# The modulation's sums by rows move from the MLP to the delta net's projection, with one load of each weight half for both rows

**Profiler page.** The page is one execution under the profiler, slowest core; times in us unless marked ns, Lnnn a source line. Parts: engine busy times, 40 slices in busy tenths (PEclk is TensorE's granted clock), DMA queues, the critical chain, the costliest instruction groups (busy, mean ns, idle before and its releaser), DMA issues. The chain is left out here.

```text
span 2855.7 us, 34545 instructions
## 1 busy us (share of the span) xinstructions
PE 2708.4 (95%) x14564; PEld 2138.3 (75%) x14564; DVE 1418.6 (50%) x1717; ACT 957.4 (34%) x1366; POOL 132.4 (5%) x225
## 2 busy tenths in 40 slices
PE   7999998899999989999999999998999999999998
PEld 6867776666767766778888888887777778877777
DVE  3165553344143156954434334234647689962854
ACT  3142122243122345543423323124455721223231
POOL 0003210000000000100000101000000000000000
PEclk9989999999999999999999999999999999999999
DMA  3123321100111112642322323113211121112341
GB/s 122 38 77 65 57 50 45 59 31 31 48 63 59 48 41 93 220 169 74 92 93 89 111 89 103 60 45 125 75 51 37 59 67 59 52 45 104 107 162 52
DMA packets 69973, 218.87 MB, mean 77 GB/s; under 512 B 8776, under 2 KB 13672, under 8 KB 69824
## 3 DMA queue, kind: packets, MB, share of 16 engines
q1 hardware_dynamic: 52416, 157.14, 16.8%
q0 software_dynamic: 17408, 59.58, 7.2%
HBM read 180.98 MB, written 35.72 MB: 76 GB/s over the span
## 5 line engine op out<-in xcount | busy, mean ns | idle before, releaser
L280 PE MATMUL psum<-mixer_in,weights_parts 128*128 128x512 f32 x3168 | 737.7, 394 | 15.0 <-PEq L183 11.3
L280 PEld LDWEIGHTS psum<-mixer_in,weights_parts 128*128 128x128 f32 x3168 | 596.7, 189 | 147.9 <-issue 13.5
L450 PE MATMUL psum<-hidden,weights_parts 128*128 128x512 f32 x1536 | 416.2, 420 | 18.1 <-ACT early_gate L474 7.6
L450 PEld LDWEIGHTS psum<-hidden,weights_parts 128*128 128x128 f32 x1536 | 293.2, 197 | 96.6 <-issue 24.0
L247 DVE TENSOR_TENSOR weights_parts<-weights_raw,weights_parts 128x1024 fp32r<-128x1024 f32 (+2 forms) x165 | 174.7, 1059 | 317.0 <-ACT weights_parts L231 316.9
L280 PE MATMUL psum<-mlp_in,weights_parts 128*128 128x512 f32 x1440 | 330.4, 391 | 0.5 <-DVE weights_parts L247 0.5
L280 PEld LDWEIGHTS psum<-mlp_in,weights_parts 128*128 128x128 f32 x1440 | 270.4, 188 | 60.0 <-DVE weights_parts L247 0.9
L280 PE MATMUL psum<-hidden,weights_parts 128*128 128x512 f32 x1104 | 253.7, 392 | 5.5 <-PEq L855 2.8
L280 PEld LDWEIGHTS psum<-hidden,weights_parts 128*128 128x128 f32 x1104 | 207.0, 188 | 52.0 <-issue 6.9
L231 ACT CAST weights_parts<-weights_raw 128x1024 fp32r<-128x1024 f32 (+2 forms) x165 | 151.0, 915 | 217.0 <-PE psum L280 187.5
L3649 DVE SCALAR_TENSOR_TENSOR y<-y,vectors 128x1009 f32<-128x1009 f32 (+14 forms) x120 | 153.1, 1276 | 3.3
(11 more groups left out here) (511 smaller groups left out, 3437.8 us busy)
## 6 DMA issues: line engine op xcount, KB each, us to landing
weights_raw<-in_w_in SPq DMA_DIRECT2D x69, 512.0 KB, 3.6
weights_raw<-in_w_mlp SPq DMA_DIRECT2D x56, 512.0 KB, 3.6
mod_weights<-in_mod_w POOLq DMA_DIRECT2D x80, 256.0 KB, 3.6
weights_raw<-in_w_gate SPq DMA_DIRECT2D x32, 512.0 KB, 3.8
gate_scratch<-early_gate SPq DMA_DIRECT2D x64, 256.0 KB, 2.0
gate<-gate_scratch POOLq DMA_DIRECT2D x32, 512.0 KB, 3.9
weights_raw<-in_w_out SPq DMA_DIRECT2D x12, 512.0 KB, 4.3
x_tokens<-in_x SPq DMA_DIRECT2D x8, 512.0 KB, 8.3
```

The source lines that it names most:

```text
L280: mm = nc.tensor.matmul(c.psum[:, bank + h, 0:cols], c.parts[:, s, wp, at], moving(k, xp, h), start=(n < halves), stop=(n >= halves * (3 * ...
L450: mm = nc.tensor.matmul(c.psum[:, bank, :], c.parts[:, s, wp, at], self.hidden[:, k, xp, h * HALF:(h + 1) * HALF], start=(k == 0 and n == ...
```

**Old kernel.**

- median of 3 executions: 2850.76 us (2850.18 to 2862.35)
- profiled execution, span of the core: 2855.7 us, mean granted TensorE clock 0.979
- TensorE busy, products: 2708.4 us, 95% of the span
- VectorE busy: 1418.6 us, 50%
- ScalarE busy: 957.4 us, 34%
- GpSimd busy: 132.4 us, 5%
- DMA, mean over the span: 77 GB/s; GpSimd's queue moved 59.58 MB
- delta net's projection, products: 51.8 to 140.0 us
- modulation's products in the MLP: 1373.1 to 1798 us

**Task.**

```python
def hybrid_layer(x, ...):
    h = rms_norm(x, norm_mix_pre)
    proj = h @ w_in                      # its first columns are the delta net's
    ...
    h2 = rms_norm(x, norm_mlp_pre)
    u = jax.nn.relu(h2 @ w_mlp_in)
    x = x + rms_norm((u * u) @ w_mlp_out, norm_mlp_post)
    return x

def second_block(x, c, ctx, c_ctx, mod_w, mod_b, ...):
    mod = jax.nn.silu(c) @ mod_w[l] + mod_b[l]              # (1, 1024) @ (1024, 3072)
    shift, scale, gate = jnp.split(mod[:, None, :], 3, axis=-1)
    mod_k = jax.nn.silu(c_ctx) @ mod_w[l] + mod_b[l]        # its gate is not used
    shift_k, scale_k, gate_k = jnp.split(mod_k, 3)
    hk = rms_norm_2(ctx, norm_g[l]) * (1.0 + scale_k) + shift_k
    h = rms_norm_2(x, norm_g[l]) * (1.0 + scale) + shift
    ...
    x = x + gate * y
```

**Modification.** The modulation becomes background of the delta net's projection, whose eight units get six weight halves each (48 in all). Each half is loaded once: VectorE multiplies it by the first row and, for the first 32 halves, by the second, into a pair of product buffers of their own, and ScalarE sums each product as before. So 80 products and sums remain, over eight units: 12 in each of the first five, then 8, 6 and 6. The weights have four buffers in place of two, both rows are loaded and put through silu at the start, and the first product waits for both. The small operations that make `times`, `plus` and `gate` follow the last unit's sums.

```diff
 class Modulation:
...
-    HALVES = [(n, 0, h) for n in range(3 * KT) for h in range(NH)] + [
-        (n, 1, h) for n in range(2 * KT) for h in range(NH)]
-    SECOND = 3 * KT * NH
-    FIRST = 4
+    RINGS = 4
+    PER_UNIT = 6
 
     def __init__(self, nc, c, t, ctx):
         self.nc, self.c, self.t = nc, c, t
-        self.w = c.sb("mod_weights", [P, 2, HALF], ctx=ctx)
-        self.row = c.sb("mod_row", [P, D], ctx=ctx)
+        self.w = c.sb("mod_weights", [P, self.RINGS, HALF], ctx=ctx)
+        self.made = c.sb("mod_products", [P, 2, HALF], ctx=ctx)
+        self.rows = c.sb("mod_rows", [P, 2, D], ctx=ctx)
         self.sums = c.sb("mod_sums", [P, 2, 3 * KT, 2], ctx=ctx)
-        self.row_loaded = [c.sem(f"mod_row_loaded_{x}") for x in range(2)]
-        self.loaded = [c.sem(f"mod_weights_loaded_{s}") for s in range(2)]
-        n = len(self.HALVES)
-        self.act = Steps(c, "act", sum([([f"silu{x}"] if m in (0, self.SECOND) else [])
-                                        + [f"summed{m}"] for m, (_, x, _) in enumerate(self.HALVES)], []))
+        self.rows_loaded = [c.sem(f"mod_row_loaded_{x}") for x in range(2)]
+        self.loaded = [c.sem(f"mod_weights_loaded_{s}") for s in range(self.RINGS)]
+        self.tiles = [(n, h) for n in range(3 * KT) for h in range(NH)]
+        self.of = [[m for m in range(self.first(i), self.first(i + 1))]
+                   for i in range(len(self.tiles))]
+        n = self.first(len(self.tiles))
+        self.act = Steps(c, "act", ["silu0", "silu1"] + [f"summed{m}" for m in range(n)])
         self.vecs = Steps(c, "vec", [f"product{m}" for m in range(n)]
                           + ["whole0", "whole1", "mod", "scale", "times", "plus", "gate"])
+        self.last = n - 1
         self.act.end()
         self.vecs.end()
 
+    def first(self, i):
+
+        both = 2 * KT * NH
+        return 2 * i if i <= both else 2 * both + (i - both)
+
     def load(self, pool):
-        for m, (n, x, h) in enumerate(self.HALVES):
-            if m in (0, self.SECOND):
-                if m:
-                    pool.wait_ge(self.vecs.sem, self.vecs.value(f"product{m - 1}"))
-                pool.dma_start(self.row[:], self.t["mod_c"][x].partition_broadcast(P)).then_inc(
-                    self.row_loaded[x], 16)
-            if m >= 2:
-                pool.wait_ge(self.act.sem, self.act.value(f"summed{m - 2}"))
-            pool.dma_start(self.w[:, m % 2, :],
+        for x in range(2):
+            pool.dma_start(self.rows[:, x, :], self.t["mod_c"][x].partition_broadcast(P)).then_inc(
+                self.rows_loaded[x], 16)
+        for i, (n, h) in enumerate(self.tiles):
+            if i >= self.RINGS:
+                pool.wait_ge(self.vecs.sem,
+                             self.vecs.value(f"product{self.of[i - self.RINGS][-1]}"))
+            pool.dma_start(self.w[:, i % self.RINGS, :],
                            self.t["mod_w"][n][:, h * HALF:(h + 1) * HALF]).then_inc(
-                               self.loaded[m % 2], 16)
+                               self.loaded[i % self.RINGS], 16)
 
     def at(self, u):
-        first = NH * (u - self.FIRST)
-        return [(m, *self.HALVES[m]) for m in range(first, first + NH)
-                if 0 <= m < len(self.HALVES)]
+        return range(self.PER_UNIT * u, min(self.PER_UNIT * (u + 1), len(self.tiles)))
 
     def on_act(self, a, u):
-        for m, n, x, h in self.at(u):
-            self.sum_half(a, m, n, x, h)
-
-    def sum_half(self, a, m, n, x, h):
-        if m in (0, self.SECOND):
-            a.wait_ge(self.row_loaded[x], 16)
-            self.nc.scalar.activation(self.row[:], self.row[:], ACT.Silu).then_inc(
-                self.act.step(f"silu{x}"), 1)
-        a.wait_ge(self.vecs.sem, self.vecs.value(f"product{m}"))
-        w = self.w[:, m % 2, :]
-        self.nc.scalar.activation(w, w, ACT.Copy, accum_out=self.sums[:, h, n, x:x + 1]).then_inc(
-            self.act.step(f"summed{m}"), 1)
+        if u == 0:
+            for x in range(2):
+                a.wait_ge(self.rows_loaded[x], 16)
+                self.nc.scalar.activation(self.rows[:, x, :], self.rows[:, x, :],
+                                          ACT.Silu).then_inc(self.act.step(f"silu{x}"), 1)
+        for i in self.at(u):
+            n, h = self.tiles[i]
+            for x, m in enumerate(self.of[i]):
+                a.wait_ge(self.vecs.sem, self.vecs.value(f"product{m}"))
+                made = self.made[:, m % 2, :]
+                self.nc.scalar.activation(made, made, ACT.Copy,
+                                          accum_out=self.sums[:, h, n, x:x + 1]).then_inc(
+                                              self.act.step(f"summed{m}"), 1)
 
     def on_dve(self, v, u):
-        for m, n, x, h in self.at(u):
-            v.wait_ge(self.act.sem, self.act.value(f"silu{x}"))
-            v.wait_ge(self.loaded[m % 2], 16 * (m // 2 + 1))
-            w = self.w[:, m % 2, :]
-            self.nc.vector.tensor_tensor(w, w, self.row[:, h * HALF:(h + 1) * HALF],
-                                         ALU.mult).then_inc(self.vecs.step(f"product{m}"), 1)
-
-    def finish(self, v, u, times, plus, gate):
-
-        if u != self.FIRST + len(self.HALVES) // NH:
-            return
+        if u == 0:
+            v.wait_ge(self.act.sem, self.act.value("silu1"))
+        for i in self.at(u):
+            h = self.tiles[i][1]
+            v.wait_ge(self.loaded[i % self.RINGS], 16 * (i // self.RINGS + 1))
+            for x, m in enumerate(self.of[i]):
+                if m >= 2:
+                    v.wait_ge(self.act.sem, self.act.value(f"summed{m - 2}"))
+                self.nc.vector.tensor_tensor(self.made[:, m % 2, :], self.w[:, i % self.RINGS, :],
+                                             self.rows[:, x, h * HALF:(h + 1) * HALF],
+                                             ALU.mult).then_inc(self.vecs.step(f"product{m}"), 1)
+
+    def finish(self, v, times, plus, gate):
+
         c, nc, vecs, mod = self.c, self.nc, self.vecs, self.sums[:, 0, :, :]
-        v.wait_ge(self.act.sem, self.act.value(f"summed{len(self.HALVES) - 1}"))
+        v.wait_ge(self.act.sem, self.act.value(f"summed{self.last}"))
...
+def project_and_modulate(nc, c, t, hidden, proj, then, modulated):
+    with ExitStack() as ctx:
+        modulation = Modulation(nc, c, t, ctx)
+        n = 8
+        def on_dve(v, q, j):
+            modulation.on_dve(v, q)
+            if q == n - 1:
+                modulation.finish(v, *modulated)
+        project(nc, c, t["w_in"], 2, n, hidden, proj, then, unroll=n,
+                background={"dve": on_dve, "pool": modulation.load,
+                            "act": lambda a, q, j: modulation.on_act(a, q)})
...
-def delta_net(nc, c, t, hidden, small, early, merged_ctx):
+def delta_net(nc, c, t, hidden, small, early, merged_ctx, modulated):
...
-            project(nc, c, t["w_in"], 2, 8, hidden, proj, early.then())
+            project_and_modulate(nc, c, t, hidden, proj, early.then(), modulated)
...
-def mlp(nc, c, t, h, y, u_parts, modulated):
+def mlp(nc, c, t, h, y, u_parts):
...
-        modulation = Modulation(nc, c, t, ctx)
...
-        def on_dve(v, q, j):
-            modulation.on_dve(v, q)
-            modulation.finish(v, q, *modulated)
...
-             background={"dve": on_dve, "pe_inner": before_hidden, "pool": modulation.load,
-                         "act": lambda a, q, j: modulation.on_act(a, q)})
+             background={"pe_inner": before_hidden})
...
```

More of the change, by code:

```diff
@@ L3007, in mlp_rows, with branches @@
             s.end()
-def branches(nc, c, t, merged_ctx):
+def branches(nc, c, t, merged_ctx, modulated):
     with ExitStack() as ctx:
@@ L3018, in branches @@
             project(nc, c, t["w_in"], 0, 2, hidden, small, (t["w_in"], 2, KT), begun=True)
-            plain = delta_net(nc, c, t, hidden, small, early, merged_ctx)
+            plain = delta_net(nc, c, t, hidden, small, early, merged_ctx, modulated)
             latent_attention(nc, c, t, hidden, small, early, plain[:, 1])
@@ L4223, in build @@
         gate = c.sb("mod_gate", [P, KT])
-        plain, early = branches(nc, c, t, merged_ctx)
+        plain, early = branches(nc, c, t, merged_ctx, (times, plus, gate))
         with ExitStack() as mlp_ctx:
@@ L4232, in build @@
             mixer_in = c.sb("mixer_in", [P, KT, 2, S], F32R, ctx=mix_ctx, side="right")
-            mlp(nc, c, t, h, y, mixer_in, (times, plus, gate))
+            mlp(nc, c, t, h, y, mixer_in)
             mlp_rows(nc, c, t, y, h, mixer_in, times, plus)
```

**Estimate beforehand.** It took TensorE to bound both the MLP and the delta net's projection. The kernel before at 2850.8, plus 7 for waits and 1 for closing operations, was given as 2858.5 us, range 2852 to 2867.

**Outcome.** The edit hardly moved the run time (+0.35%).

The changed kernel takes 2863.83 us (median of 20 executions, 2858.38 to 2873.48) against 2854.17 us (20 executions, 2848.54 to 2864.42): a ratio of 1.0035 with a 95% interval of 1.0025 to 1.0045, so 10.0 us more (7.1 to 12.8). The profiled executions, 2858.5 and 2855.7 us in span, lie closer together than the medians: of the twenty of each kernel, that of the changed kernel is the fourth fastest and that of the kernel before the second slowest.

What follows compares the result with a forecast made beforehand.

Steps and rivals of the forecast that it cites:

- That the MLP gives nothing back: MLP: TensorE works without a gap, so taking 80 products and sums off VectorE and ScalarE there gives back nothing.
- The round: Delta net's projection: VectorE and ScalarE take 12.6 us for a round of twelve products, 1.6 over TensorE's unit.
- The late start: Delta net's projection: the first product waits for two rows and two silus, about 10 us in.
- The sum of the waits: Delta net's projection: the seventh unit's weights are split 73 us in, TensorE wants them after 66: 7 us lost.
- The end of the stage: End of the projection: the lighter last units cost nothing more but for the closing small operations, about 1 us.
- That the loads move only two at a time and make the projection 18 us longer: Projection: 24 pairs of loads need 98 us, ending some 18 us late, kernel at 2869 us; slower in all 0.17.
- That nothing behind gives it back: Stages behind the projection: none gives back the 7 us of waits and 1 us of closing operations lost.

**Why the prediction held, and which of its terms were off.**

The forecast was 2858.5 us, a change of 7.7 us, called no change within half a per cent, on the slow side. (Its terms, 2850.8 for the kernel before, 7 for waits and 1 for the end, make 2858.8.) Measured were 2863.83 us and a ratio of 1.0035, 10.0 us (7.1 to 12.8). Of the 5.3 us between forecast and measurement 3.4 are the kernel before, forecast from a median of three executions, 2850.76 us, where twenty gave 2854.17.

The main cause of the slowdown: the projection of the delta net takes 103.2 us in place of 89.5. Its eight units (128 output rows each, 48 matrix products) keep TensorE busy 11.0 us each, but in program order VectorE and ScalarE now make twelve products and sums before they copy the unit's result and split the next weights into their high and low parts, and that round takes 12.84 us. Of the 13.7 us lost, 7.7 are TensorE's waits for split weights, 4.6 a longer wait at the stage's end and 1.4 more busy time. With six products a unit, all 48 loads kept, no wait for split weights was left and the projection took 90.4 us.

That the total came out near the forecast is in part luck: the projection lost 13.7 us where the forecast had 8, but only 10.0 of them show in the kernel's time.

- **That the MLP gives nothing back** held. TensorE was busy without a gap there, and the MLP takes 610.3 us from its first product to the next stage's with the modulation in it, with it moved, and with it left out altogether. Taking 48 us off VectorE and 55 off ScalarE in those 427 us moved nothing.
- **The round**, forecast at 12.6 us (six pairs of 1.46, then the last sum, the copy and the split), measured 12.84; a pair takes 1.55 us, because a product waits until the sum two before it has freed its buffer. With four product buffers in place of two the round fell to 11.3 to 11.5 us (12.0 for the first) and the waits of TensorE from 7.7 to 1.1 us. Four of the five waits were nearly alike, 1.56 to 1.99 us. The Trainium skill, page "Perfetto Trace Analysis", section "Optimization Strategy", says that the same gap repeated on the engine that should be saturated can mean too few buffers for the next tile; the runs agree, since two more product buffers took away 6.6 of those 7.7 us.
- **The late start**, estimated at 10 us after the stage's start, was 10.2. With the rows loaded one stage earlier it was 5.2 us, and two waits were left of five, 3.2 us in place of 7.7.
- **The sum of the waits**, forecast at 7 us, was 7.7, and 1.4 us of busy time came with them, as a unit that follows a gap and ends before one shows 11.28 us and not 11.0.
- **The end of the stage** was mis-sized. The forecast had 1 us for the closing small operations and let the lighter last units catch up; the wait there grew by 4.6 us. The step that failed is that it counted loads as free in the last units, where each load is used once: VectorE waits for them there, 2.1 and 1.0 us at the longest. With four loads in place of 48 the wait at the end fell from 6.0 to 2.1 us, so 3.9 us of it are the loads, and 0.8 are left of the growth, near the 1 us of the closing operations. The loads cost this because the two engines were already late: the sixth unit's result was copied from 134.18 us on, 9 us after TensorE had finished it. With six products a unit each of the 48 loads is used once as well, and the wait at the end was 2.2 us, 0.9 over the kernel before. The Trainium skill, page "DMA: Bandwidth & Descriptors", section "Anatomy of one DMA — SWDGE (gpsimd) path", fits a load of this kind as about 2.0 us plus its bytes over 436 GB/s; by that a load of 256 KB takes an estimated 2.6 us. The trace has 2.7 us for the shortest and 3.2 for the median, near it.
- **That the loads move only two at a time and make the projection 18 us longer**, which the forecast named as the strongest way to a clear slowdown, did not come: the loads cost 3.9 us, at the end alone.
- **That nothing behind gives it back** is not borne out by the totals. The projection lost 13.7 us and the kernel 10.0 (7.1 to 12.8). With the modulation left out the projection was as before and the kernel 2.9 us faster (0.3 to 5.4); with six products a unit the projection lost 0.9 and the kernel was 6.0 us faster (3 to 9). The MLP is excluded by its 610.3 us.

  In the two profiled executions the difference lies between the projection and the MLP: those stages took 1179.7 us in place of 1190.9, with TensorE busy 1102.1 us in place of 1111.9 for the same products, and from 785 to 805 us a granted clock of 1.00 in place of 0.83. But these two executions lie at opposite ends of their kernels' ranges (2860.3 us in 2858.4 to 2873.5, and 2862.4 in 2848.5 to 2864.4), so the 11.2 us are not the size of the effect.

  Over all executions the mean granted clock was 0.9817 in the changed kernel and 0.9806 over 30 of the kernel before. An estimate of the time at the full clock, span times granted clock of each execution, comes to 2810.1 and 2796.9 us in the mean, 13.2 apart, nearly what the projection lost. So in this comparison most of the missing 3.7 us goes with a higher granted clock; why it was higher no run shows.

  In the other runs the clock does not explain it all. With four product buffers the clock was 0.9800 against 0.9808 in the kernel before executed beside it, the other way, and the same estimate leaves the kernel 4.7 us slower where the projection lost 8.6; with six products it leaves it 1.3 us faster, with the modulation left out 2.1. Executions of one kernel differ by up to 18 us, so one profile each can't place 2 to 4 us. This stays open.

**What to carry to other kernels.**

Idle engines beside a saturated TensorE can take more work only up to its unit less their own duties: here two products a unit cost nothing in the MLP, six cost under 1 us of the projection, and twelve made the round of VectorE and ScalarE 12.84 us against TensorE's 11.0. Work moved out of a stretch where TensorE has no gaps gives nothing back, however much it relieves the others; so ask first what waits there. When each load is used once in place of twice, the time to hide it halves. That costs where the engines are already late: 3.9 us at the end of the stage with twelve products in the first units, under 1 us with six in all of them.

**What was not expected of the hardware.**

Two rows of 512 KB, each one row spread over all partitions, took 7.2 and 7.8 us to land when issued together, against 6.0 alone, and the four weight loads issued behind them up to 10.5 us, against 3.2 in the median of the later ones: the first weights were late with the rows. With four product buffers VectorE's products and ScalarE's sums ran at 0.6 us each side by side (eight products in 4.9 us), where two buffers gave one product every 0.78 us.
